# Hybrid decoder trunk: gates ahead of softmax, and the weight split ahead of an entry's first attention point, on VectorE

## The edit

In VectorE's program alone, the two gates of a point now stand ahead of the softmax of that point, and in an entry the split of the next entry's weight stands ahead of all attention work of the entry's points instead of behind the first of them. The work itself stays the same.

```diff
                 if p == 9:
                     gate_sample(m)
+                if 14 <= p < 30 and p % 2 == 0:
+                    gate_prompt(m, p - 14)
+                    gate_prompt(m, p - 13)
                 if 10 <= p < 26 and p % 2 == 0:
                     soft(m, p - 10)
                     soft(m, p - 9)
                     norm(m, p - 10)
                     norm(m, p - 9)
-                if 14 <= p < 30 and p % 2 == 0:
-                    gate_prompt(m, p - 14)
-                    gate_prompt(m, p - 13)
...
                     if e < size:
-                        for i in range(3):
-                            if i == 1:
-                                split_lo(ph, it, e + 1)
-                            if m is not None:
+                        split_lo(ph, it, e + 1)
+                        if m is not None:
+                            for i in range(3):
                                 attend(m, attend_points(e, i))
```

## The program it belongs to

```python
def sink_attend(q, k, v, bias, sinks):
    s = jnp.einsum('...qhgd,...khd->...hgqk', q, k).astype(jnp.float32) * (ATT_HEAD_DIM ** -0.5) + bias
    sink = sinks.astype(jnp.float32)[..., None, None]
    mx = jnp.maximum(jnp.max(s, axis=-1, keepdims=True), sink)
    p = jnp.exp(s - mx)
    p = p / (jnp.sum(p, axis=-1, keepdims=True) + jnp.exp(sink - mx))
    return jnp.einsum('...hgqk,...khd->...qhgd', p.astype(v.dtype), v)

def attention_branch(h, w_in, w_out, sinks, buf_k=None, buf_v=None):
    proj = h @ w_in
    q, k, v, z = jnp.split(proj, [ATT_INNER, ATT_INNER + ATT_KV_WIDTH, ATT_INNER + 2 * ATT_KV_WIDTH], axis=-1)
    ...
    y = (o * jax.nn.silu(z)) @ w_out
```

## Baseline

| what | value |
|---|---|
| median of 3 runs | 2095.98 us (2094.49 to 2096.19) |
| profiled execution, its own time | 2094.49 us |
| its span | 2092.9 us |
| mean granted TensorE clock | 0.994 |
| TensorE busy | 2041.6 us (98%) |
| VectorE busy | 933.3 us (45%) |
| ScalarE busy | 634.8 us (30%) |
| GpSimd busy | 150.0 us (7%) |
| TensorE busy in 270 to 391 us, one turn of the attention loop | 120.38 of 121.00 us |

### Profiler output for the unedited kernel

The page is one execution under the profiler, slowest core; times in us unless marked ns, Lnnn a source line. Parts: engine busy times, 40 slices in busy tenths (PEclk is TensorE's granted clock), DMA queues, the critical chain, the costliest instruction groups (busy, mean ns, idle before and its releaser), DMA issues.

```text
span 2092.9 us, 36940 instructions
## 1 busy us (share of the span) xinstructions
PE 2041.6 (98%) x15739; PEld 1790.1 (86%) x15739; DVE 933.3 (45%) x1479; ACT 634.8 (30%) x1124; POOL 150.0 (7%) x160
## 2 busy tenths in 40 slices
PE   5999999999999999989999999999999999999998
PEld 2589999999999666669999999999999999985676
DVE  3543736456485222255453525243444435363223
ACT  3224434433343211254222222231223222232221
POOL 0001312212031000000000000000000000001000
PEclk9999999999999999989999999999999999999999
DMA  9962122222113877753222322313232323228522
GB/s 361 403 248 100 62 88 78 85 81 81 65 62 112 321 291 312 302 208 124 81 105 81 109 84 73 124 44 124 81 121 84 102 84 102 83 109 327 219 81 106
DMA packets 57651, 298.60 MB, mean 143 GB/s; under 512 B 6265, under 2 KB 6673, under 8 KB 30305
## 3 DMA queue, kind: packets, MB, share of 16 engines
q1 hardware_dynamic: 47760, 252.33, 31.9%
q0 software_dynamic: 9024, 43.70, 6.0%
q10 hardware_dynamic: 720, 0.36, 0.1%
HBM read 277.32 MB, written 23.11 MB: 144 GB/s over the span
## 4 chain that ended last, share of the span: by engine, by line
PE 94%; DVE 3%; DMA 1%; ACT 1%; issue 1%; DVEq 0%; ACTq 0%
PE PJ L872 56%; PE PJ L1135 15%; PE MX L1065 3%; PE PJ L899 2%; PE PJ L1157 2%; PE MX L1101 1%; PE MX L1018 1%; PE MX L994 1%; PE MX L841 1%; DMA obuf<-in_w_front 1%; PE MX L1304 1%; PE MX L1292 1%; PE MX L1004 1%; DMA gT<-in_g_T 1%; PE MX L1307 1%
## 5 line engine op out<-in xcount | busy, mean ns | idle before, releaser
L872 PE MATMUL PJ<-h_hi,w_hi 128*128 128x272 f32 x3200 | 675.8, 292 | 0.0
L872 PE MATMUL PJ<-h_hi,w_lo 128*128 128x272 f32 x3200 | 661.9, 288 | 0.0
L872 PE MATMUL PJ<-h_lo,w_hi 128*128 128x272 f32 x3200 | 660.1, 288 | 0.0
L872 PEld LDWEIGHTS PJ<-h_hi,w_hi 128*128 128x128 f32 x3200 | 502.3, 188 | 25.4 <-issue 22.0
L872 PEld LDWEIGHTS PJ<-h_lo,w_hi 128*128 128x128 f32 x3200 | 502.7, 188 | 0.0
L872 PEld LDWEIGHTS PJ<-h_hi,w_lo 128*128 128x128 f32 x3200 | 500.0, 189 | 0.0
L1853 DVE TENSOR_TENSOR w_lo<-raw,w_hi 128x2048 fp32r<-128x2048 f32 x94 | 215.4, 2291 | 254.6 <-ACT w_hi L1406 254.1
L1406 ACT ACTIVATE w_hi<-raw 128x2048 fp32r<-128x2048 f32 x94 | 179.3, 1907 | 12.0 <-PE PJ L899 9.3
L1135 PE MATMUL PJ<-w_hi,h_hi 128*128 128x512 f32 x448 | 181.7, 406 | 0.0
L1135 PE MATMUL PJ<-w_hi,h_lo 128*128 128x512 f32 x448 | 176.5, 394 | 0.0
L1135 PE MATMUL PJ<-w_lo,h_hi 128*128 128x512 f32 x448 | 176.0, 393 | 0.0
(11 more groups left out here) (367 smaller groups left out, 2084.7 us busy)
## 6 DMA issues: line engine op xcount, KB each, us to landing
arena<-in_w_ada SPq DMA_DIRECT2D x64, 1024.0 KB, 8.1
raw<-in_w_in_mlstm SPq DMA_DIRECT2D x52, 1024.0 KB, 4.9
raw<-in_w_in_attn SPq DMA_DIRECT2D x36, 1024.0 KB, 4.9
obuf<-in_w_front SPq DMA_DIRECT2D x32, 1024.0 KB, 8.4
raw<-in_w_out_attn SPq DMA_DIRECT2D x16, 1024.0 KB, 11.2
raw<-in_w_out_mlstm SPq DMA_DIRECT2D x16, 1024.0 KB, 4.9
obuf<-in_w_in_mlstm SPq DMA_DIRECT2D x12, 1024.0 KB, 8.3
arena<-in_state_C POOLq DMA_DIRECT2D x8, 1024.0 KB, 6.8
```

The source lines that it names most:

```text
L872: last = mm(PJ[:, 2 * pair + f, 0:HT], w, h[:, k, HT * f:HT * f + HT], start=(k == 0 and n == 0), stop=(k == KT - 1 and n == 2))
```

## Forecast, written ahead of the run

TensorE, busy nearly all the time, was taken to bound the attention stage. Stalls of 4.1 us per group, 16.4 in all, less 1.7 saved, made about 15 us: 2111 us, 0.7% slower, range 2099 to 2121.

## Timing with the edit

Slower: a run takes 1.3% more time than it did.

The changed kernel took 2121.73 us (median of 4 runs, 2121.64 to 2122.66) against 2095.23 us for the kernel before, measured beside it (2092.60 to 2096.19). That is 26.5 us slower, ratio 1.013 with a 95% interval of 1.0112 to 1.0147.

The account below looks back on a forecast made before the run.

Parts of the forecast that it names:

- The gates: Attention stage: gates put ahead of the softmax remove TensorE's waits on their accumulator bank reads, saving at most 1.7 us.
- The delay of the pair: First points of entries: split and gates start the softmax pair 2.3 us later; TensorE stalls about 1.3 us, 16.4 in all.
- The pair's length: Softmax pair on VectorE at an entry's first point: taken from the old trace as 5.05 us, 377.94 to 382.99.
- The time of w_hi: ScalarE before an entry's first point: w_hi taken as done at 377.03, the scores ending at 377.87.
- the prediction's mechanism: Attention stage, 16 first points: the split ahead delays the softmax pair beyond its 0.94 us slack, 16.4 us in all.
- The strongest way to the other side: Most entries: early w_hi fits the split into VectorE's 2.1 us idle; about 2094.3 us; chance of within 0.2%: 0.10.

## Looking back

### Why the prediction had the direction right and the size wrong

The prediction was 2111 us with a range of 2099 to 2121 us; 2121.7 us were measured, 26.5 us slower where 15 to 16 had been forecast.

**The main cause.** VectorE's split of the next weight, 2.29 us, was put ahead of the softmax pair of an entry's first point. TensorE needs that pair's result about 6 us after it has made the scores, the pair itself takes 5 us, and so each of 16 first points now makes TensorE wait: 19.3 us in the profile, where it had not waited for the pair at all. About a third of the 26.5 us comes from the delay by itself; the rest comes because the delayed pair also meets GpSimd's fold, two elementwise products of about 1.3 us each behind the transposes (17.5 us, below). With the split alone moved the kernel is 22.4 us slower; with the gates alone moved it is 3.0 us faster; with only the wait for w_hi put ahead, and the split's work left behind the pair, it is 4.6 us slower.

**The gates: the saving was not there in this change.** The prediction took off 1.7 us for them, the sum of TensorE's waits on them. Moved alone they gave 3.0 us (2091.3 against 2094.3 us): in the attention stage TensorE's idle time went from 2.3 us to nothing and its busy time fell by 0.9 us, so that a stop costs a little more than its idle time. But with the split moved as well they lengthen the way to the pair, and moving them cost 4.1 us more (26.5 against 22.4 us).

**The delay of the pair: the step that failed.** The prediction took one undisturbed place of the old trace, with w_hi (the high part of the next weight, which the split reads) done 0.84 us ahead of the scores' end, a pair of 5.05 us and a slack of 0.94 us, and got 1.3 us of waiting there and 16.4 us in all. At seven of the 16 places TensorE now waited 1.76 to 1.84 us. The prediction kept two things constant that the change moves.

- The pair's length. VectorE's L2004, which reads two operands from the on-chip memory, and GpSimd's fold L712 do not run at the same time. In the old order a pair could meet the fold too (L2004 took 598 ns in the mean, 427 undisturbed): six of the 16 first-point pairs took 5.7 to 6.0 us, which just fitted into the 6.05 us that TensorE gives them, and TensorE never waited for one. In the new order the split holds the fold back (2.91 us instead of about 1.3), the second fold then falls on the late pair, and at 12 of the 16 first points L2004 takes 1.08 to 1.09 us, so that the pair there takes 5.5 to 5.7 us. At ten of the 16 third points it takes 1.13 to 1.25 us. The mean over all is 694 ns.
- The time of w_hi. ScalarE rounds the next weight behind the exponentials of the pair before. Where the L2004 of that pair met a fold, the pair took 5.8 instead of 5.05 us, and w_hi was ready only 0.42 to 0.49 us ahead of the scores' end, at the seven places of the longest waits; there the first point's pair started 2.65 to 2.71 us after its scores. With the small fold w_hi came 1.2 us ahead at the inner places, and the pair started 1.9 us after the scores.

With GpSimd's fold cut to a sixteenth of its work, which leaves most of the attention's prompt probabilities out of the result, the change cost 9.0 us (2099.6 us against 2091.0 us, each against its own measurement of the kernel before) instead of 26.5. So the prediction's mechanism taken by itself is worth 9.0 us, and it had been put at 16.4: TensorE then waited at 12 of the 16 places only, for 0.4 to 0.6 us. The other 17.5 us come from meeting GpSimd in an order that has no slack left, and the prediction has no term for that. The two errors point in opposite ways, so that it is luck that the forecast came within 11 us.

The Trainium skill states this in "SBUF — State Buffer", section "SBUF: two separate sides": VectorE and GpSimd share one pair of ports by an exclusive lock that an operation holds for its whole length, and a VectorE operation with two SBUF inputs needs it against a GpSimd operation that reads SBUF. The trace agrees: the fold that began at 242.13 ended 1.15 us after the split, at 245.04 us, and L2004 at 245.49 ended 0.28 us after the second fold. Both are some 0.14 us less than the operation takes undisturbed, so by these rows a small part of it is not held up. L2001, which reads one large operand from SBUF and the other from the accumulator banks, stayed at 0.74 to 0.75 us throughout.

**The clock: left out.** TensorE's granted clock fell to 1.2 GHz for 3.4 us behind three of the 16 places, after a wait of 1.16 to 1.23 us and one of 0.60 us close behind it, which cost 5.1 us by estimate (half of each stretch). It fell in two places with the split alone moved, for 3.4 us each, and in none with the wait alone, half of the split, or the changed kernel with the small fold. These 5.1 us are part of the 17.5; about 1.9 us of them came back as shorter waits at the next first point.

**The strongest way to the other side** was that w_hi comes early enough for the split to fit into VectorE's idle time. It did not happen: w_hi came 0.4 to 2.0 us ahead of the scores' end at the 16 places, less than the 2.29 us of the split, and VectorE idled 2.08 us ahead of the split at the place of 241.60 us, waiting for w_hi.

**How the wait, the first half and the second half add up.** The wait alone put ahead: 4.6 us over the kernel before. Half of the split ahead: 8.4 us. All of it: 26.5 us. Not proportional, because a later pair first slides out of the fold's way (L2004 1.55 us with the wait alone, 0.85 us with half of the split) and with the whole split meets the fold again, which the split has held back (1.09 us), while TensorE's waits grow to where the clock falls.

**How the 17.5 us divide.** In the profiled runs the change added 17.0 us of idle time to TensorE's attention stage with the full fold and 6.5 us with the small one, and 10.0 against 2.9 us of busy time. So of the 17.5 us some 10.5 are waiting, 5.1 are the clock by the estimate above, and 2 are other longer work around the stops.

What stays open: how the 10.5 us of waiting divide between the longer L2004 of a first point and the later w_hi, why pairs at third points meet the fold more often, and why the clock fell behind three places and not behind four others with the same waits.

### What to carry to other kernels

An engine at 45% busy can set the pace where its answer has a deadline: compare the time from when its input is ready to when the bottleneck engine reads its result, and put work with no deadline (here the split for the next entry) behind it, not ahead. When work is moved so that the slack turns negative, don't take the durations of the old trace as they stand: look at what the delayed operation will now run beside, and which later work then comes late in its turn. Of two moves in one change each can have its own sign, and the sign can depend on the other: the gates moved alone gained 3.0 us, and moved on top of the split they lost 4.1 us.

### What the runs showed of the hardware

- A VectorE operation on two on-chip operands and a GpSimd elementwise operation take turns, but for some 0.14 us. The same 128x256 operation took 427 ns alone, and 1.55 us when a 1.28 us fold began 0.01 us ahead of it; the fold took up to 2.91 us behind a split. Over 64 instances the loss was 11.0 us before (38.3 us against 64 x 0.427) and 17.1 us after (44.4 us), but it cost the kernel 3.7 us in one order and 21.2 us in the other.
- Two waits of TensorE of 1.22 and 0.60 us, 0.44 us of work between them, could bring the granted clock to 1.2 GHz for 3.4 us. That happened behind three of seven places with such a pair (1.16 to 1.23 and 0.60 us); the pairs of 1.18 and 0.60 us at 230 us and of 1.22 and 0.60 us at 506 us, for two, were followed by full clock. With the split alone moved it fell behind waits of 0.66, 0.60 and 0.43 us, at two places.
